# Expert rows added to the residual rows in memory by an indirect accumulating transfer

### Which function is being tuned?

```python
def run(xs):
    xb, e = xs
    return (jax.nn.silu(xb @ w_gate[e]) * (xb @ w_up[e])) @ w_down[e]
...
out = jnp.zeros((N, D), h.dtype).at[t_buf].add(y_buf * w_buf[:, None].astype(h.dtype))
...
x = x + gt2[:, None, :] * hier_moe(h, w_router_group[l], w_router_expert[l], w_up[l], w_gate[l], w_down[l])
...
return rmsnorm(x, g_norm_final)
```

### Which lines change?

Each item's rows are added straight into `x1_dram`. The table now carries the weight of each place beside its row number; the hidden values are multiplied by the weight, and the item's result by `gt2`, as VectorE takes it out of PSUM (ScalarE took half of it before). GpSimd then issues an indirect transfer with addition, one item after the other, which leaves out places without a row. The gathers leave such places out too. `y_dram`, its zeroing, its stores and the final gathers are gone. The final stage loads the eight tiles of `x1_dram` once the last addition is done, and normalises them. The router's 16 pairs of one-hot operations become a few wide ones.

```diff
-    parts["token"] = p[:, None] + P * np.arange(T)[None]
+    parts["token"] = p[:, None] + P * np.arange(T)[None] - NO_TOKEN
...
-        y_dram = nc.dram_tensor("y_dram", (MAX_ITEMS * P, D), F32).ap()
...
-            for t in range(2, NF):
+            for t in range(T):
                 sp.dma_start(WF["x"][t], x1_dram[tile(t), :]).then_inc(G(f"ld_x{t}"), 16)
             for t in range(T):
                 sp.wait_ge(G("f_out"), t + 1)
-                sp.dma_start(out[tile(t), :], WF["x"][t % NF]).then_inc(G(f"slot{t % NF}"), 16)
-                n = t - 1 + NF
-                if NF <= n < T:
-                    sp.wait_ge(G(f"slot{n % NF}"), 16 + 16 * (n // NF))
-                    sp.dma_start(WF["x"][n % NF], x1_dram[tile(n), :]).then_inc(G(f"ld_x{n}"), 16)
-            for s in range(NF):
-                sp.wait_ge(G(f"slot{s}"), 16 + 16 * (T // NF))
+                sp.dma_start(out[tile(t), :], WF["x"][t]).then_inc(G(f"slot{t % 4}"), 16)
+            for s in range(4):
+                sp.wait_ge(G(f"slot{s}"), 16 + 16 * (T // 4))
...
+            own(nc.gpsimd.memset(WM["Xg"], 0.0), G("xg_clear"))
             pool.wait_ge(G("r_done"), 1)
             pool.wait_ge(G("st_xn"), 16 * T)
+            pool.wait_ge(G("st_x1"), 16 * T)
...
-                    in_offset=bass.IndirectOffsetOnAxis(ap=gidx[:, s:s + 1], axis=0)).then_inc(G(f"ld_rows{s}"), 16)
+                    in_offset=bass.IndirectOffsetOnAxis(ap=gidx[:, s:s + 1], axis=0),
+                    bounds_check=S - 1, oob_is_err=False).then_inc(G(f"ld_rows{s}"), 16)
+            def add_rows(s):
+                nc.gpsimd.indirect_dma_start(
+                    out=x1_dram, out_offset=bass.IndirectOffsetOnAxis(ap=sidx[:, s:s + 1], axis=0),
+                    in_=WM["Y"][:, s], in_offset=None, bounds_check=S - 1, oob_is_err=False,
+                    compute_op=ALU.add).then_inc(G(f"st_y{s}"), 16)
+            def column(table, i):
+                return table[:, i:i + 1] if known(i, PEELED + 1) else table[:, bass.ds(i, 1)]
+            def take_place(i, s):
+                nc.gpsimd.tensor_copy(sidx[:, s:s + 1], column(tbl, i)).then_inc(G("m_place"), 1)
+            def take_weight(i, s):
+                nc.gpsimd.tensor_copy(wcol[:, s:s + 1], column(tw, i)).then_inc(G("m_w"), 1)
...
+                if not known(i, 1):
+                    pool.wait_ge(G("m_place"), i)
+                    if not known(i, 2):
+                        pool.wait_ge(G(f"st_y{s}"), 8 * (i - s))
+                    pool.wait_ge(G("m_yd"), i)
+                take_place(i, s)
+                if not last:
+                    take_weight(i + 1, 1 - s)
+                if not known(i, 1):
+                    add_rows(1 - s)
             steps(pool, rounds, step)
+            pool.wait_ge(G("st_y0"), 8 * count(rounds))
+            pool.wait_ge(G("m_yd"), count(rounds))
+            pool.wait_ge(G("m_place"), count(rounds))
+            take_weight(count(rounds) - 1, 1)
+            add_rows(1)
...
-            def gather_pair(t):
-                s = t % NF
-                if t >= NF:
-                    pool.wait_ge(G("f_sum"), t - NF + 1)
-                for e, name in enumerate(("y1", "y2")):
-                    column = gidx[:, 2 * s + e:2 * s + e + 1]
-                    own(nc.gpsimd.tensor_copy(column, srow[:, e, t:t + 1]))
-                    nc.gpsimd.indirect_dma_start(
-                        out=WF[name][s], out_offset=None, in_=y_dram,
-                        in_offset=bass.IndirectOffsetOnAxis(ap=column, axis=0)).then_inc(G(f"f_y{s}"), 16)
...
-            def zero_rows(n):
-                n, h = divmod(n, 2)
-                rows = slice(n * MAX_ITEMS // 4 * P, (n + 1) * MAX_ITEMS // 4 * P)
-                act.dma_start(y_dram[rows, 512 * h:512 * h + 512].rearrange("(i p) c -> p i c", p=P),
-                              zero[:, :].unsqueeze(1).to_broadcast([P, MAX_ITEMS // 4, 512]))\
-                    .then_inc(G(f"st_y{h}"), 16)
...
-            def down_half(i, s, after):
-                act.wait_ge(G("m_used"), after + 1)
-                act.wait_ge(G(f"st_y{s}"), 8 * (i - s) + 64)
-                nc.scalar.activation(WM["Y"][:, s, 0:512], PS[:, 5, :], ACT.Copy).then_inc(G("m_ya"), 1)
-            def store(i, s):
-                act.wait_ge(G("m_ya"), i + 1)
-                act.wait_ge(G("m_yd"), i + 1)
-                rows = slice(i * P, (i + 1) * P) if known(i, PEELED) else bass.ds(i * P, P)
-                act.dma_start(y_dram[rows, :], WM["Y"][:, s]).then_inc(G(f"st_y{s}"), 16)
...
-            act.wait_ge(G("m_idx"), count(rounds) + 1)
-            act.wait_ge(G("st_y0"), 8 * count(rounds) + 64)
-            act.wait_ge(G("st_y1"), 8 * count(rounds) + 64)
+            act.wait_ge(G("m_hlo"), count(rounds))
+            act.wait_ge(G("st_y0"), 8 * count(rounds))
+            act.wait_ge(G("st_y1"), 8 * count(rounds))
             own(A(small[:, 62:63], expo[:, 0:1], ACT.Copy), G("m_end"))
-            def f_scale(t):
-                act.wait_ge(G(f"f_y{t % NF}"), 32 * (t // NF + 1))
-                y1 = WF["y1"][t % NF]
-                own(A(y1, y1, ACT.Copy, scale=sw[:, 0, t:t + 1]), G("f_scaled"))
-            f_scale(0)
             for t in range(T):
-                if t < T - 1:
-                    f_scale(t + 1)
-                act.wait_ge(G("f_sum"), t + 1)
-                own(A(WF["sq"], WF["x"][t % NF], ACT.Square, accum_out=small[:, 53 + t % 2:54 + t % 2]), G("f_sq"))
+                act.wait_ge(G(f"ld_x{t}"), 32)
+                own(A(WF["sq"], WF["x"][t], ACT.Square, accum_out=small[:, 16 + t:17 + t]), G("f_sq"))
...
-            for n in range(2 * T):
-                e, t = divmod(n, T)
-                if n >= 2:
-                    dve.wait_ge(G("r_acc"), n - 1)
-                own.go(V.tensor_scalar(WR["ohp"][:, n % 2], c("iota"), WR["r"][:, e, t:t + 1], None, ALU.is_equal))
-                own.go(V.tensor_scalar(WR["ohi"][:, n % 2], c("iota")[:, 0:64], WR["q"][:, e, t:t + 1],
-                                       c("token")[:, t:t + 1], ALU.is_equal, ALU.mult), G("r_oh"))
+            ohp, ohi = WR["ohp"], WR["ohi"]
+            own.go(V.tensor_tensor(ohi[:, :, 1], c("iota")[:, 0:TBL].unsqueeze(1).to_broadcast([P, 16, TBL]),
+                                   q16.unsqueeze(2).to_broadcast([P, 16, TBL]), ALU.is_equal))
             own.wait()
-            dve.wait_ge(G("r_acc"), 2 * T)
-            own(V.tensor_copy(tbl[:, :], PS[:, 2, 0:TBL]), G("r_done"))
+            for e in range(2):
+                own.go(V.tensor_tensor(ohi[:, 8 * e:8 * e + 8, 0], ohi[:, 8 * e:8 * e + 8, 1],
+                                       c("token").unsqueeze(2).to_broadcast([P, T, TBL]), ALU.mult))
+            own.go(V.tensor_tensor(ohp[:, 0:8], c("iota").unsqueeze(1).to_broadcast([P, 8, P]),
+                                   r16[:, 0:8].unsqueeze(2).to_broadcast([P, 8, P]), ALU.is_equal))
+            own.wait()
+            for e in range(2):
+                own.go(V.tensor_tensor(ohi[:, 8 * e:8 * e + 8, 1], ohi[:, 8 * e:8 * e + 8, 1],
+                                       sw[:, e, :].unsqueeze(2).to_broadcast([P, T, TBL]), ALU.mult),
+                       G("r_oh") if e == 0 else None)
+            own.go(V.tensor_tensor(ohp[:, 8:16], c("iota").unsqueeze(1).to_broadcast([P, 8, P]),
+                                   r16[:, 8:16].unsqueeze(2).to_broadcast([P, 8, P]), ALU.is_equal), G("r_oh"))
+            dve.wait_ge(G("r_acc"), 1)
+            own(V.tensor_copy(tw[:, :], PS[:, 2, TBL:2 * TBL]))
+            own(V.tensor_scalar(tbl[:, :], PS[:, 2, 0:TBL], float(NO_TOKEN), None, ALU.add), G("r_done"))
...
                 dve.wait_ge(G("m_used"), after + 1)
-                dve.wait_ge(G(f"st_y{s}"), 8 * (i - s) + 64)
-                V.tensor_copy(WM["Y"][:, s, 512:1024], PS[:, 6, :]).then_inc(G("m_yd"), 1)
+                if not known(i, 2):
+                    dve.wait_ge(G(f"st_y{s}"), 8 * (i - s))
+                V.tensor_tensor(WM["Y"][:, s], PS[:, 5:7, :].rearrange("p b c -> p (b c)"), gt2, ALU.mult)\
+                    .then_inc(G("m_yd"), 1)
...
                 dve.wait_ge(G("m_used"), place(i, s, UP[1])[0] + 1)
-                V.tensor_tensor(WM["h"], WM["hs"], PS[:, 3, :], ALU.mult).then_inc(G("m_h"), 1)
+                dve.wait_ge(G("m_w"), i + 1)
+                V.scalar_tensor_tensor(WM["h"], WM["hs"], wcol[:, s:s + 1], PS[:, 3, :], ALU.mult, ALU.mult)\
+                    .then_inc(G("m_h"), 1)
...
                 s = t % 2
-                xf, y1, y2 = WF["x"][t % NF], WF["y1"][t % NF], WF["y2"][t % NF]
-                dve.wait_ge(G(f"f_y{t % NF}"), 32 * (t // NF + 1))
-                dve.wait_ge(G("f_scaled"), t + 1)
-                own(V.scalar_tensor_tensor(y1, y2, sw[:, 1, t:t + 1], y1, ALU.mult, ALU.add))
-                own(V.tensor_tensor(y1, y1, gt2, ALU.mult))
-                dve.wait_ge(G(f"ld_x{t}"), 32)
```

(101 more changed lines are left out.)

### What does the profiler show before the change?

One profiled execution on the slowest core, in us unless ns is written; L12 is line 12 of the kernel. 1 busy time (PEld: TensorE's weight loads), 2 busy tenths in 40 slices (PEclk: granted clock), 3 DMA queues, 4 the chain that ended last, 5 costly groups with the idle time before them and its releaser, 6 DMA issues.

```text
span 1919.2 us, 19711 instructions
## 1 busy us (share of the span) xinstructions
PE 1657.2 (86%) x6542; PEld 1090.3 (57%) x6542; DVE 1389.6 (72%) x1888; ACT 724.3 (38%) x819; POOL 170.6 (9%) x173
## 2 busy tenths in 40 slices
PE   2899999999999999468889998359999999999950
PEld 1346554444445545444555666248888888888840
DVE  6323776899778888886655322559999999999948
ACT  4000563000001001121332333037777777777733
POOL 0000000000111111100000000021101101101015
PEclk8899999999999999689999997669999999999985
DMA  9039202200100000672210101079999999999947
GB/s 363 1 132 377 111 1 88 82 14 36 44 6 6 6 12 6 222 257 99 78 49 17 44 28 44 22 291 423 422 411 414 414 412 415 414 414 411 400 161 257
DMA packets 85358, 355.29 MB, mean 185 GB/s; under 512 B 7984, under 2 KB 12208, under 8 KB 60720
## 3 DMA queue, kind: packets, MB, share of 16 engines
q1 hardware_dynamic: 56496, 268.51, 35.3%
q0 software_dynamic: 11776, 44.04, 6.2%
q10 hardware_dynamic: 17024, 41.95, 5.7%
HBM read 295.75 MB, written 58.72 MB: 185 GB/s over the span
## 4 chain that ended last, share of the span: by engine, by line
PE 45%; DVE 7%; ACT 2%; DMA 2%; issue 1%; POOL 0%; POOLq 0%; DVEq 0%; ACTq 0%
PE PS L1610 9%; PE PS L1612 9%; PE PS L1611 9%; PE PS L1572 5%; PE PS L1526 3%; PE PS L1516 3%; PE PS L1605 1%; PE PS L1546 1%; PE PS L1582 1%; DVE wlo L1295 1%; PE PS L1629 1%; ACT WK L730 1%; DVE WK L994 1%; DVE raw L1354 1%; DVE BIG L994 1%
## 5 line engine op out<-in xcount | busy, mean ns | idle before, releaser
L1295 DVE TENSOR_TENSOR wlo<-raw,whi 128x2048 fp32r<-128x2048 f32 x192 | 436.1, 2287 | 45.5 <-ACT whi L757 45.5
L757 ACT ACTIVATE whi<-raw 128x2048 fp32r<-128x2048 f32 x192 | 363.4, 1911 | 56.5 <-DVE WK L1314 45.6
L1414 PE MATMUL PS<-BIG 128*128 128x512 f32 (+1 forms) x768 | 297.5, 543 | 8.6 <-DVE BIG L888 7.5
L1493 PE MATMUL PS<-BIG 128*128 128x512 f32 x512 | 221.6, 593 | 1.4 <-DMA BIG<-in_w_in 0.7
L1414 PEld LDWEIGHTS PS<-BIG 128*128 128x128 f32 x768 | 134.9, 192 | 150.2 <-issue 148.2
L1610 PE MATMUL PS<-whi,xhi 128*128 128x512 f32 x512 | 203.4, 397 | 7.3 <-DVE wlo L1295 6.5
L1612 PE MATMUL PS<-whi,xlo 128*128 128x512 f32 x512 | 200.5, 392 | 0.0
L1611 PE MATMUL PS<-wlo,xhi 128*128 128x512 f32 x512 | 199.9, 390 | 0.0
L973 DVE MAX8 m<-KV 128x8 f32<-128x384 f32 (+5 forms) x192 | 171.6, 894 | 6.0
L974 DVE MATCH_REPLACE8 KV<-m,KV 128x384 f32<-128x384 f32 (+5 forms) x192 | 168.1, 875 | 0.0
L1493 PEld LDWEIGHTS PS<-BIG 128*128 128x128 f32 x512 | 96.7, 190 | 121.7 <-issue 118.6
(11 more groups left out here) (243 smaller groups left out, 2118.9 us busy)
## 6 DMA issues: line engine op xcount, KB each, us to landing
raw<-in_w_gate SPq DMA_DIRECT2D x64, 1024.0 KB, 7.6
raw<-in_w_up SPq DMA_DIRECT2D x64, 1024.0 KB, 7.7
raw<-in_w_down SPq DMA_DIRECT2D x64, 1024.0 KB, 6.8
y_dram<-zero ACTq DMA_DIRECT2D x8, 3072.0 KB, 14.2
BIG<-in_w_in SPq DMA_DIRECT2D x9, 2048.0 KB, 8.7
BIG<-in_w_ada POOLq DMA_DIRECT2D x8, 2048.0 KB, 9.3
y_dram<-WK ACTq DMA_DIRECT2D x32, 512.0 KB, 7.5
BIG<-in_w_ada SPq DMA_DIRECT2D x4, 2048.0 KB, 20.6
```

The source lines that it names most:

```text
L757: nc.scalar.activation(whi[:, slot], raw[:, q], ACT.Copy).then_inc(G("m_hi"), 1)
L1295: V.tensor_tensor(wlo[:, slot], raw[:, q], whi[:, slot].bitcast(F32), ALU.subtract)\
L1414: last = mm(PS[:, u % 4, 0:w], hT[:, k, tile(t)], ring[n % 2][:, k, 0:w], start=(k == 0), stop=(k == KD - 1))
L1493: last = mm(PS[:, k, :], hT[:, d, tile(t)], wb[k][:, d, :], start=(d == 0), stop=(d == KD - 1))
```

### What were the times without the change?

| What | Value |
|---|---|
| Median time | 1916.66 us (1916.6 to 1916.66, 3 runs) |
| The profiled execution's own time | 1921.34 us |
| Its span | 1919.2 us |
| TensorE matmul busy | 1657.2 us, 86% of the span |
| VectorE busy | 1389.6 us, 72% |
| ScalarE busy | 724.3 us, 38% |
| GpSimd busy | 170.6 us, 9% |
| Memory read, written | 295.75 MB, 58.72 MB |

### Did it help?

Run time went up by 14.0%.

The changed kernel takes 2185.78 us (2183.98 to 2187.41, 4 runs) against 1916.66 us: a ratio of 1.1402, with a 95% interval of 1.1384 to 1.142. It is 269 us slower. The profiled spans are 2182.2 and 1919.2 us.

| Stretch (by the profiled spans) | Before | After | Difference |
|---|---|---|---|
| Start to the first gather's issue | 1263.21 us | 1255.50 us | -7.7 |
| First gather's issue to the last result out of PSUM | 594.3 us | 895.2 us | +300.9 |
| Last result out of PSUM to the end | 61.7 us | 31.5 us | -30.2 |

What follows compares the result with a forecast made beforehand. TensorE was taken to bound the expert loop, which keeps its pace; with nothing counted for the router, the stage after it closes at 1886 us of a 1919.2 us span, 33 us earlier. Predicted: 1884 us, range 1875 to 1895.

Steps and rivals of the forecast that it cites:

- so I expect the loop to keep its pace: Expert loop: TensorE stays the limit; VectorE's some 17 us more over 31 items fits in its 47 us free.
- No more traffic than before: Expert loop, DMA engines busy 0.98: each item gathers and adds only real rows, about 64 of 128, so no extra traffic.
- the strongest way to end slower: Expert loop: additions in memory delay weights, 2 us per item, 64 us, about 1948 us; chance of slower overall 0.11.
- The final stage: After the loop: one VectorE pass a tile, about 1.5 us apart, final store 3.8 us, end 33 us earlier.
- The router: Router, ahead of the expert loop: no gain or loss counted.

### Why was the prediction wrong?

**The main cause.** The change makes GpSimd wait for VectorE's result of an item before it issues the next gather, and TensorE needs that gather before it can go on. Putting this wait alone into the old kernel, with no addition and no new transfer, cost 151 us. Moving the gather ahead of the wait in the changed kernel, with every addition kept, took it from 2185.78 to 1915.78 us. The item period tells the same: 17.76 us before, 28.05 us with the change, 22.82 us with the wait alone. A gather took 10.40 us from issue to landing, and when it was issued only after the result, TensorE stood still for about 8.4 us in every item. The rest of the loss comes with the new work in the same ring: between result and gather GpSimd took 5.24 us in the changed kernel and 2.40 us with the wait alone, and the gather 10.40 us against 8.84.

**The step that failed** was "so I expect the loop to keep its pace". It compared busy times in a stretch of the loop: TensorE 544.63 of 550 us, VectorE 502.75, 0.54 us more for VectorE in each item. These sums were right. VectorE's new operation took 1.22 us where the old copy took 0.68, and VectorE never became the limit. But a sum of busy times says only that the work fits. It says nothing of the order in which one engine's program waits. GpSimd, busy for 54.09 us of the 550, has no term in it, and an engine that is nearly free can still hold a gather behind a wait. The diff showed the order: wait for the result, copy, add, and only at the next step gather. The old trace had the price of a gather too, a median of 8.7 us from issue to landing. In the changed kernel's trace GpSimd kept to the order of its program: the gather's index copy began after the addition's issue had begun (1618.46 and 1617.42 us), with 19.5 us of waiting ahead of both. The Trainium skill says so of the queue, in "TensorE: Matmul & The Clock Gate", section "Architectural detail: the array is 16× 32×32, not 1× 128×128": GpSimd is a strict first-in, first-out queue for each of its cores. The trace agrees.

**Traffic.** "No more traffic than before" held in bytes (355 MB moved by the DMA engines before, 305 MB after) and missed the cost. The profile counts the same bytes with additions and with plain writes. With the gather moved ahead, the DMA engines were busy 0.98 as before but moved 363 GB/s instead of 400, gate weights landed after 13.8 us instead of 7.6, and the period was 18.96 us. With plain writes in place of additions it was 17.75 us and the kernel took 1880.16 us. So an addition in memory takes about 1.2 us of a full loop for each item more than a plain write, and with the order put right the kernel's 1915.78 us would still have missed the range of 1875 to 1895. The prediction named this as the strongest way to end slower, at 2 us per item and 1948 us. It is a real cost, but not the cause here: in the changed kernel with its order kept, plain writes saved only some 4 us of the 269.

**The final stage.** The mechanism was right and the size close: 33 us were forecast and 30.2 measured (61.7 us from the last result to the end before, 31.5 after). The passes came 1.67 us apart instead of 1.5, and 5.2 us instead of 3.8 lay behind the last one.

**The router.** Nothing was counted for it, and the two traces differ by 1.0 us there.

**TensorE's clock** made the loss larger. Full in the old loop, it had a mean granted clock of 1.00. With a wait in each item this fell to 0.85 over the stretch, and the eight transposes behind the wait of 8.1 us at 1630.59 us took 1.97 us at a granted clock of 0.50, the lower level of 1.2 GHz. In the old chain they took 0.90 us at 1.00, the 2.4 GHz level. That is 1.1 us more in a turn of the ring.

### What carries over to other kernels?

When a change gives an engine a wait for a late result, look at what stands behind that wait in the same engine's program, and follow it around the ring until it comes back. Busy shares tell whether work fits, not whether its order lets it run: here the gather of the next item stood behind the wait, and issuing it first gave back 270 us. Once the order is right, an addition in memory on full DMA engines has a price of its own, here 1.2 us for each item over a plain write.

### What was not expected of the hardware?

- GpSimd's copy of 128 single values took 2.00 us in the changed loop, beside VectorE's subtractions of two SBUF operands, and 0.18 us at 2132.29 us, with VectorE idle. The copy that began at 1615.13 us ended as VectorE's 2.28 us subtraction did, which had started at 1614.81. The Trainium skill has this in "SBUF — State Buffer", section "Who interferes with whom": a VectorE instruction with two SBUF inputs contends with a GpSimd instruction that reads SBUF. The trace agrees, and 2.00 us of the ring's 5.24 us on GpSimd are this copy.
- A gather issued 2.7 us after another indirect transfer took about 2.95 us to issue and a median of 10.4 us to land, whether that other one added or only wrote. In the kernel with the gather moved ahead, 4.9 us after it, these were 1.08 and 9.3 us, and in the old kernel with the wait alone, with no such transfer ahead of it, 0.97 and 9.0 us. The DMA engines were busy 0.69, 0.98 and 0.85 in these loops, and no run changed the distance alone, so the cause stays open.
- An addition keeps the DMA engines longer than its bytes tell: with the same 14,080 packets, GpSimd's indirect transfers took 121 us of the 16 engines with additions and 96 us with plain writes, and the weights landed after 13.6 to 13.8 us against 8.5 to 9.4 us. What the added time is spent on stays open.
